# The final norm's scaling of a tile on GpSimd instead of VectorE in a hybrid encoder layer

**Profile.** The page is one execution under the profiler, slowest core; times in us unless marked ns, Lnnn a source line. Parts: engine busy times, 40 slices in busy tenths (PEclk is TensorE's granted clock), DMA queues, the critical chain, the costliest instruction groups (busy, mean ns, idle before and its releaser), DMA issues.

```text
span 2796.7 us, 39930 instructions; the slowest of 8 cores (2779.0 to 2796.7 us)
## 1 busy us (share of the span) xinstructions
PE 2366.2 (85%) x12217; PEld 1099.4 (39%) x12448; DVE 1575.9 (56%) x2458; ACT 1353.8 (48%) x2295; POOL 69.4 (2%) x188
## 2 busy tenths in 40 slices
PE   2688886579599979997999799989998999899996
PEld 1344443234244334443444344334443444444443
DVE  1777765734654475457555754565457555755351
ACT  2666664524644454545354535453545364536231
POOL 0000000010000100000000000000000000000000
PEclk9889988599799999998999999989999999899998
DMA  8545537496477665454545554455445544453553
GB/s 193 135 137 142 142 103 162 113 217 175 96 187 186 181 162 189 131 152 118 188 131 153 124 191 131 149 130 187 137 136 142 176 147 123 128 181 119 120 154 98
DMA packets 161947, 417.19 MB, mean 149 GB/s; under 512 B 25296, under 2 KB 48592, under 8 KB 159568
## 3 DMA queue, kind: packets, MB, share of 16 engines
q1 hardware_dynamic: 149936, 373.13, 44.4%
q0 software_dynamic: 11808, 41.49, 9.4%
HBM read 378.98 MB, written 77.07 MB: 163 GB/s over the span
## 4 chain that ended last, share of the span: by engine, by line
PE 63%; DVE 15%; issue 9%; ACT 6%; DMA 6%; DVEq 0%; SPq 0%; ACTq 0%; POOL 0%; POOLq 0%
PE ps L485 54%; DVE sb_BQ L1238 2%; PE ps L577 2%; DVE sb_nT L1214 2%; ACT L841 2%; PE ps L692 2%; PE ps L494 1%; DMA sb_mring<-wscr 1%; DVE sb_h L1214 1%; DMA sb_mring<-wall 1%; PE ps L523 1%; DVE sb_W L1307 1%; DVE sb_X L1389 1%; DVE sb_MT L1223 1%; DMA sb_rsF<-pos 1%
## 5 line engine op out<-in xcount | busy, mean ns | idle before, releaser
L485 PE MATMUL ps<-sb_nF,sb_fring 128*128 128x512 bf16 x2753 | 660.7, 389 | 15.8 <-DMA sb_fring<-wscr 7.3
L485 PE MATMUL ps<-sb_nT,sb_mring 128*128 128x512 bf16 x2263 | 532.4, 386 | 48.8 <-DVE sb_nT L1214 33.7
L485 PEld LDWEIGHTS ps<-sb_nF,sb_fring 128*128 128x128 bf16 x2816 | 277.8, 100 | 349.2 <-issue 41.4
L485 PEld LDWEIGHTS ps<-sb_nT,sb_mring 128*128 128x128 bf16 x2304 | 226.5, 99 | 328.8 <-issue 70.0
L485 PE MATMUL ps<-sb_act,sb_fring 128*128 128x512 bf16 x1373 | 325.5, 385 | 6.8 <-POOL sb_act L1710 4.4
L841 ACT ACT_TABLE_LOAD x178 | 228.4, 1283 | 37.0 <-PE ps L494 32.5
L1499 DVE TENSOR_TENSOR sb_act<-sb_cv,ps 128x510 bf16<-128x510 f32 x176 | 120.2, 683 | 177.5 <-ACT sb_cv L1130 138.3
L485 PEld LDWEIGHTS ps<-sb_act,sb_fring 128*128 128x128 bf16 x1408 | 138.0, 99 | 166.1 <-issue 17.6
L1019 ACT ACTIVATE sb_PT<-ps 128x512 bf16<-128x512 f32 (+1 forms) x192 | 100.9, 585 | 140.8 <-PE ps L679 140.7
L1130 ACT ACTIVATE sb_cv<-sb_cv 128x510 f32<-128x510 f32 x176 | 111.9, 636 | 87.1 <-DVE sb_cv L1490 86.4
L877 ACT CAST sb_S<-sb_W 128x512 bf16<-128x512 f32 x128 | 79.2, 618 | 149.5 <-DVE sb_W L1307 137.5
(11 more groups left out here) (186 smaller groups left out, 2978.5 us busy)
## 6 DMA issues: line engine op xcount, KB each, us to landing
sb_mring<-wscr SPq DMA_DIRECT2D x154, 512.0 KB, 4.0
sb_fring<-wscr SPq DMA_DIRECT2D x154, 512.0 KB, 3.8
sb_fring<-wscr SPq DMA_DIRECT2D x112, 352.0 KB, 3.1
sb_mring<-gvscr SPq DMA_DIRECT2D x64, 512.0 KB, 4.5
sb_h<-x SPq DMA_DIRECT2D x28, 1024.0 KB, 10.1
sb_fring<-wall POOLq DMA_DIRECT2D x38, 512.0 KB, 7.3
out<-sb_h SPq DMA_DIRECT2D x14, 1024.0 KB, 9.8
sb_mring<-wall POOLq DMA_DIRECT2D x22, 512.0 KB, 9.4
```

Source lines behind the costliest of these rows:

```text
L485: ins = pe.matmul(ps, wt[:, o:o + 128], rhs(k), start=start and k == 0, stop=stop and k == nk - 1)
```

**Timings so far.**

- median of 3 runs: 2859.32 us (2800.98 to 3053.55)
- profiled execution: 2797.72 us, span 2796.7 us (cores 2779.0 to 2796.7)
- TensorE, busy: 2366.2 us (85%)
- VectorE, busy: 1575.9 us (56%)
- ScalarE, busy: 1353.8 us (48%)
- GpSimd, busy: 69.4 us (2%)
- mean granted TensorE clock: 0.927 of full speed
- chain that ended last: TensorE 63%, VectorE 15%, issue 9%, ScalarE 6%, DMA 6%

**Computes.**

```python
def rms_norm(x, g):
    xf = x.astype(jnp.float32)
    y = xf * lax.rsqrt(jnp.mean(xf * xf, axis=-1, keepdims=True) + NORM_EPS) * g.astype(jnp.float32)
    return y.astype(x.dtype)

def reference(x, mem, positions, ...):          # BATCH 8, SEQ 4096, D_MODEL 1024, DEPTH 1
    h = x
    for l in range(DEPTH):
        n = rms_norm(h, norm_mix[l])
        h = h + token_mixers(n, ...)             # HGRN2 scans both ways, and window attention
        n = rms_norm(h, norm_mem[l])
        h = h + memory_cross_attention(n, ...)
        n = rms_norm(h, norm_ffn[l])
        h = h + conv_ffn(n, ...)                 # D_FF 2816
    return rms_norm(h, final_norm)               # the change is in this norm
```

**Patch.** For tiles 0 to 6 the eight `scalar_tensor_tensor` operations of the final norm on VectorE (512 elements per partition each, h times the channel gain times rsF, in place) are replaced by four `tensor_tensor` operations on GpSimd, of four blocks (4 x 512 elements) each: for each half of the tile one multiply by rsF, repeated over the blocks, and one by the gain, repeated over the positions. Tile 7 keeps the VectorE form. The stores wait for the GpSimd operation of their half, and ScalarE, which writes rsF, first waits for the GpSimd work on the tile before.

```diff
@@ act_program, down(t)
+            if t:
+                act_w.wait_ge(*of("fin", t - 1, 7))
             rsqrt(("fin", t), ps_of("ms", ("fin", t))[:, :], rsF[:])
@@ dve_program, down(t)
             for half in range(2):
-                scale_norm(("fin", t), range(4 * half, 4 * half + 4), lambda k: hw(t, k), lambda k: hw(t, k), "g_fin", rsF[:])
+                if last:
+                    scale_norm(("fin", t), range(4 * half, 4 * half + 4), lambda k: hw(t, k), lambda k: hw(t, k), "g_fin", rsF[:])
@@ pool_program, down(t)
+                if n >= 18 and t < NT - 1:
+                    k = 4 * n - 72
+                    out = h[:, t % 2, k:k + 4, H0 - 1:H0 - 1 + T]
+                    pool_w.wait_ge(*of("rs", ("fin", t)))
+                    pool.tensor_tensor(out, out, rsF[:].unsqueeze(1).to_broadcast([128, 4, T]), ALU.mult).then_inc(*sig("fin", "scaled", t, k))
+                    pool_w.wait_ge(*of("fin", "scaled", t, k))
+                    pool.tensor_tensor(out, out, pr("g_fin", k, k + 4).unsqueeze(2).to_broadcast([128, 4, T]), ALU.mult).then_inc(*sig("fin", t, k + 3))
@@ sp_program, down(t)
-                    sp_w.wait_ge(*of("nrm", ("fin", t), 4 * half + 3))
+                    sp_w.wait_ge(*(of("nrm", ("fin", t), 4 * half + 3) if t == NT - 1 else of("fin", t, 4 * half + 3)))
```

**Effect.** The kernel now needs 0.75% more time.

The kernel with the change took 2819.22 us in its profiled execution (span 2817.8 us), against 2797.72 us before. The ratio over repeated executions is 1.0075, 95% interval [1.0056, 1.0095]: about 21 us slower. Executions in which one die ran at a lower granted clock are left out of every ratio here.

The account below looks back on a forecast made before the run. The prediction took VectorE to set the pace where the change acts. From 2797.72 us it took 33 for scaling removed, added 72 for VectorE held and 10 for late weight loads, about 2845; it predicted 2842 us, range 2792 to 2885.

Parts of the forecast that it names:

- VectorE sets the pace in the scan stage, and taking the scaling away wins 5.5 us in each of six tiles: Scan stage, tiles 2 to 7, second pass: removing two batches of final-norm operations from VectorE's queue wins at most 33 us.
- A GpSimd operation on 4 x 512 elements takes 4 us, a tile 16 us: GpSimd's four new operations per tile: at least 2.1 us each, estimated 4 us, 16 us a tile, beside the recurrence.
- VectorE is held, for about 12 us a tile: Recurrence: VectorE held for most of a GpSimd operation at about four two-SBUF-input steps, 12 us a tile against 5.5 removed.
- The masks on PT: VectorE operations with two SBUF inputs, expected to be held by GpSimd like the recurrence's multiply; no size of their own.
- At the last-but-one tile weight loads come late by 10 us: Stores following GpSimd stand ahead of weight loads in SyncE's queue; TensorE already waits 7.30 us there; about 10 us, once.
- In the scan stage the weight loads have slack: Scan stage: stores about 10 us later, issued ahead of the next stage's weight loads, cost nothing there.
- If VectorE isn't held, the kernel gets faster, 2775 us: Strongest opposing case: 33 us won, 10 lost at the last-but-one tile, 2775 us; within 2%, an outcome given 0.62.
- The sum: Whole kernel, on the profiled 2797.72 us: minus 33, plus 72, plus 10, about 2845 us.

**Why the direction was right and the size was not.**

The kernel became 21 us slower (0.75%), and the main cause is that GpSimd's multiplies hold VectorE. VectorE's decay multiply in the recurrence, with both inputs in SBUF, waits whenever it starts under a GpSimd operation that reads SBUF, until that operation ends: 3.36 us in place of 0.68 us in one case, 44.8 us in all, against about 33 us of scaling taken off VectorE. These kernels separate the hold from the second loss, weight loads that come late because SyncE's queue waits for GpSimd's result (times as shares of the kernel before):

| GpSimd's work on tiles 0 to 6 | stores issued by | time |
|---|---|---|
| none, and no scaling | SyncE | 0.986 |
| memsets of the same blocks: writes, reads nothing | GpSimd | 0.991 |
| memsets of the same blocks | SyncE | 1.0038 |
| multiplies | GpSimd | 1.0065 |
| multiplies: the change | SyncE | 1.0075 |

With the stores in GpSimd's queue the hold costs 1.55%, 43 us. With the stores in SyncE's queue taking the hold away gives back only 0.37%, about 10 us (the intervals of the two kernels overlap), since the late weight loads then cost more. So either loss hides most of the other, and the two can't simply be added.

- **VectorE sets the pace in the scan stage, and taking the scaling away wins 5.5 us in each of six tiles.** Right. With the scaling left out altogether a tile took 271.9 us in place of 277.1 us, and the kernel about 0.986 of the time before; some 6 us of that came at tile 6, where a wait for weights fell from 7.3 to 1.3 us.
- **A GpSimd operation on 4 x 512 elements takes 4 us, a tile 16 us.** Right: 3.81 to 4.26 us, 15.7 us a tile. The page "GPSIMD Engine Reference" of the Trainium skill, section "4.1 Engine selection", puts two-input operations on GpSimd at about twice VectorE's time. Here the ratio is smaller: 3.81 us against 4 x 0.68 us for VectorE's free multiply of 512 elements with both inputs in SBUF, 1.4. The work still takes 15.7 us in place of 6.0 us, since VectorE did both factors in one operation.
- **VectorE is held, for about 12 us a tile.** The mechanism was right and the size was the step that failed: 7.5 us a tile. The forecast took four multiplies at 3 us each, most of a GpSimd operation. In the trace the four held ones of a tile lost 2.7, 2.4, 0.3 and 2.0 us: each lost what was left of the GpSimd operation at its start (2.82, 2.50, 0.47 and 2.15 us), less 0.14 us, and so did all 24 in six tiles. Between them VectorE ran work that isn't held (the U step and other operations that read PSUM), which used up part of GpSimd's time; the third multiply came so late for that reason. The masks on PT, which the prediction also expected to be held, never started under one of these GpSimd operations; they took 420 ns on average, as before (421 ns). The term was 6 x 4.5 = 27 us too large. The terms of the forecast add up to 2847 us (it wrote 2845, and settled on 2842); 27 us less is 2820 us, and 2819 us was measured.
- **At the last-but-one tile weight loads come late by 10 us.** Right in kind, smaller. The scaling took 15.1 us there in place of 5.4 us, so the last store could leave 9.7 us later, but TensorE's wait grew from 7.3 to 13.7 us, by 6.4 us.
- **In the scan stage the weight loads have slack.** Wrong by a little in the change, and by much without the hold. With the change TensorE waited 4.3 us there in two waits. With memsets, where VectorE isn't held, it waited 35.0 us in seven waits on MLP weights over the span (23 us in six scan stages), and the 33 us gain was gone (1.0038). With the stores issued by GpSimd, so that SyncE waits for nothing at that place, the memset kernel took 0.991. So the hold covers a second limit of nearly the same size, 36 us by these two: SyncE's queue, where stores that wait for the slower GpSimd stand ahead of loads.
- **If VectorE isn't held, the kernel gets faster, 2775 us.** That rival left out the same second limit. With memsets VectorE wasn't held, and the kernel took 2809 us in its profiled execution, 1.0038 of the time before.
- **The sum.** 33 us less, 45 us for the hold, 6 us and 4 us for the late weights: 22 us more, against 21 us by the ratio. The forecast had 33 less and 82 more. That the sum closes is in part luck, since its terms depend on each other: without the 45 us it would give a kernel well under the time before, and the memset kernel was over it.

The page "SBUF — State Buffer" of the Trainium skill, section "Who interferes with whom", states that a VectorE instruction with two SBUF inputs contends with a GpSimd instruction that reads SBUF and not with one that only writes it. The trace agrees on both halves: mean 1035 ns beside multiplies and 684 ns beside memsets. The section also says that the order of issue decides which of the two blocks. That agrees as well: the multiplies that started second ended 0.54 us after the GpSimd operation, and GpSimd's own operation grew from 3.81 to 4.26 us where VectorE's multiply was still at work when it began.

What stays open: how much of the 21 us would go if only the late weights were taken away. Neither attempt at it was clean, since moving the stores back in SyncE's queue made the kernel before itself take 1.0227 of its time, and issuing them from GpSimd moved 12 us of waits to the other ring.

**What to carry to other kernels.**

Work given to GpSimd isn't off the path while it reads SBUF: count the VectorE operations with two SBUF inputs that will start under it, and price each by what is left of the GpSimd operation, not by its whole length. Here GpSimd operations of some 3.8 us beside a recurrence with 0.7 us steps took back 7.5 us a tile for the 5.5 us that they freed. Then look at who waits for the slower result: a store that stands in the same queue as weight loads delays them all, and that limit shows only once the first is gone.

**What the runs showed of the hardware beyond that.**

- GpSimd's memset of 4 x 512 fp32 elements took 1.81 us, less than half of its multiply of the same size (3.81 us), while one of 512 elements took 524 ns. So four times the time of the small one, 2.1 us, which the prediction took as the least for one new operation, isn't a floor for a memset of 4 x 512.
- The multiplies themselves took 3.81 and 3.61 us where no recurrence ran beside them (tile 6), and up to 4.26 us beside it.
- Busy time of a held engine hides the wait: the 3.36 us multiply counts as busy, so VectorE's share stayed at 56% with 56 operations fewer. The mean and the longest of a group's durations show it (mean 1035 ns, median 684 ns, longest 3850 ns).
